# Expert gate and up matmuls with the weights stationary in blocks of 64 columns, and a ring slot given back in two parts

## The chip, the cores and the metric

One core of one Trainium2 chip runs the whole program. The metric is device time in microseconds (us), the median of several runs of one launch.

## The reference, cut to what matters

An encoder trunk of two layers on 512 tokens of width 1024, all in float32. Each layer ends in a mixture of experts, and that is where the change is:

```python
D_MODEL, SEQ, DEPTH = 1024, 512, 2
N_EXPERTS, EXPERT_DIM, TOP_K = 64, 256, 8
...
def moe_ffn(x, router_w, router_b, w_gate, w_up, w_down, sh_gate, sh_up, sh_down):
    ...
    def expert_block(args):
        toks, rw, e = args
        xb = x_pad[toks]
        hb = jax.nn.silu(xb @ w_gate[e]) * (xb @ w_up[e])
        return (hb @ w_down[e]) * rw[:, None].astype(xb.dtype)
    ...
    shared = (jax.nn.silu(xt @ sh_gate) * (xt @ sh_up)) @ sh_down
    return (routed + shared).reshape(B, S, D)
```

Each of the 64 experts of a layer has 3 MB of weights (gate and up 1024 x 256, down 256 x 1024), so the two layers read 403 MB of expert weights.

## The kernel before, in words

The program is written engine by engine, with semaphores between the engines. In a layer's expert stage every expert has room for NB = 96 tokens, and the 64 experts are taken one after the other, four ("a quad") to a turn of the loop.

**The ring.** Weights go through a ring of four slots in SBUF (SLOTS, line 51); expert n of a layer uses one slot, with gate, up and down side by side. SyncE issues the loads: load_expert (line 493) issues gate, up and down, all three on the slot's semaphore slot_full; load_experts (line 501) fills the four slots first, and then (line 511) waits for down_mm, so that expert n is loaded once the down matmuls of expert n - 4 are done.

**TensorE**, for expert n (expert_step, line 684): wait for the slot and for the gathered tokens; gate_up (line 656) with the tokens stationary (128 x 96, for each of 8 parts of the contraction) and 512 columns of gate and up streaming, into 96 partitions of PSUM bank 2; for six of the first eight experts one or two pieces of the shared expert (SHARED, line 55, eight pieces in all); down of expert n - 1 (line 671), four matmuls of 512 columns; turn_hidden (line 664), two transposes of the hidden activations into bank 3. A float32 matmul is two instructions in the trace, each with its own load of the stationary operand; a float32 transpose is one. Once in a quad slot_table (line 625) adds small bf16 matmuls.

**ScalarE** (expert_step, line 972): SiLU of the gate half, half of the output of expert n - 1, then the copy of the transposed hidden activations to SBUF (line 981). **VectorE** (line 1323): the product with the up half (line 1328), the 32x32 transposes of the tokens of expert n + 2 (line 1312), the slot tables, and the other half of the output of expert n - 1. **GpSimd** gathers tokens by indirect DMA for expert n + 4 (line 1555) and scatters the output of expert n with an add (line 1576), one scatter after the other.

What sets the order of the work is each engine's program order and these waits. The quads 2 to 14 of a layer are one loop in TensorE's program (line 705); the others are written out. Where other layers' weights go through the same ring, full_value (line 67) works out the count that a slot's semaphore must reach.

Of the kernel before, what the change touches and what calls it, by code (L numbers as in the profile page):

```python
# [12 lines left out]
ALU = mybir.AluOpType  # L13
ACT = mybir.ActivationFunctionType
# [4 lines left out]
D = 1024  # L19
T = 512  # L20
NT = T // P
NK = D // P
# [10 lines left out]
E = 64  # L33
FE = 256
FC = FE // P
# [10 lines left out]
NB = 96  # L46
# [3 lines left out]
BLOCKS = NB // 32  # L50
SLOTS = 4
SLOT = 3 * D * FE // P
PER_ITEM = 48

SHARED = {2: (0, 1), 3: (2,), 4: (3,), 5: (4,), 6: (5,), 7: (6, 7)}

IT_WIN, IT_DFT, IT_WOUT, IT_SH0 = 0, 2, 3, 5
IT_EXP = (6, 6 + E + 7)
# [4 lines left out]
def slot_of(item):  # L63
    return item % SLOTS


def full_value(item):

    return PER_ITEM * (item // SLOTS + 1)


def build(nc, t, out):

    with ExitStack() as ctx:
# [13 lines left out]
        ident = consts[:, 0:128]  # L88
# [32 lines left out]
        _, qkv_w, rot_w, qkT_w, aT_w, fw_w, gain_w, sm_w, tmp_w = carve(  # L121
            96, NT * QKV_WIDTH, NT * 640, 5 * T, 4 * T, 1024, 128, 96, 1280)
# [17 lines left out]
        _, uT_w, v_w, ws_w, wsT_w, bv_w, bs_w, bu_w = carve(96, CH * T, NT * D, D, D, D, D, CH)  # L140
# [10 lines left out]
        router = work[:, 12424:12424 + NK * E].rearrange("p (j e) -> p j e", j=NK)  # L151
        rb_w = work[:, 12936:12936 + E]
        (_, sc_w, sel_w, selm_w, rep_w, m8_w, g_w, cmp_w, rank_w, mask_w, tab_w, pe_w, pi_w,
         ix_w, ix4_w, place_w, sh_w, xgT_w, sil_w, h_w, hT_w, y_w) = carve(
            96, NT * E, NT * E, NT * E, NT * E, 256 + 32, 160, 3 * 256, NT * E, NT * E // 2,
            NT * E * 3, 4 * NT * NB // 2, 24 + 8, 4 * E + 16, BLOCKS * (E + 8), 4 * NB, 2 * D, 2 * NK * NB, 2 * FE, 2 * FE, 2 * FC * NB, 2 * D)
# [30 lines left out]
        sil = sil_w.rearrange("p (b f) -> p b f", b=2)  # L187
        hid = h_w.rearrange("p (b f) -> p b f", b=2)
# [10 lines left out]
        ps = ctx.enter_context(nc.psum_tensor("ps", [P, 8, 512], F32))  # L199
# [27 lines left out]
        def expert(slot):  # L227
            w = ring[:, slot, :]
            return (w[:, 0:2048].rearrange("p (j f) -> p j f", j=NK),
                    w[:, 2048:4096].rearrange("p (j f) -> p j f", j=NK),  # L230
                    w[:, 4096:6144].rearrange("p (c d) -> p c d", c=FC))


        x_in, const_in, bconst_in = [sem(f"x_in{tt}") for tt in range(NT)], sem("const_in"), sem("bconst_in")
        slot_full = [sem(f"slot_full{s}") for s in range(SLOTS)]
        lnp_in, small_in = sem("lnp_in"), sem("small_in")
        ln_stats, ln_std, ln_done = sem("ln_stats"), sem("ln_std"), sem("ln_done")
        perm_done = sem("perm_done")
# [29 lines left out]
        gu_mm, silu_done, h_done, h_tr, hT_done = (sem(n) for n in ("gu_mm", "silu_done", "h_done", "h_tr", "hT_done"))  # L268
# [178 lines left out]
        def _(sp):  # L447
# [42 lines left out]

            load_shared(IT_SH0, 0)

            def load_expert(l, e, slot):
                g, u, d = expert(slot)
# [3 lines left out]
                sp.dma_start(d, t["exp_w_down"][l, bass.ds(e, 1), :, :].rearrange("a (p c) d -> p (a c) d", c=FC))\  # L498
                    .then_inc(slot_full[slot], 16)

            def load_experts(l, frees):

                for u in range(SLOTS):
                    sp.wait_ge(*frees[u])
                    if u == SLOTS - 1:
                        sp.wait_ge(gathered[1], 16 * BLOCKS * (l * E // 4 + 1))
                    load_expert(l, u, slot_of(IT_EXP[l] + u))
                with sp.Fori(1, E // SLOTS) as i:
                    for u in range(SLOTS):

                        sp.wait_ge(down_mm, i * SLOTS + (l * E + u - SLOTS + 1))
                        load_expert(l, i * SLOTS + u, slot_of(IT_EXP[l] + u))

            load_experts(0, [(four_mm, 4), (wout_mm, NT), (wout_mm, NT), (shg_mm, 4)])

# [26 lines left out]
        def mm(o, lhsT, rhs, first, last):  # L542
            return nc.tensor.matmul(o, lhsT, rhs, start=first, stop=last)  # L543

        @block.tensor
        def _(pe):
# [35 lines left out]
            def moe(l):  # L582
# [61 lines left out]
                base = l * E  # L644
# [10 lines left out]

                def gate_up(n, u):

                    w = ring[:, slot_of(IT_EXP[l] + u), 0:4096].rearrange("p (a j f) -> p j a f", a=2, j=NK)
                    for j in range(NK):
                        ins = mm(ps[0:NB, 2, :].rearrange("p (a f) -> p a f", a=2), xgT[:, u % 2, j, :], w[:, j, :, :],  # L660
                                 j == 0, j == NK - 1)
                    ins.then_inc(gu_mm, 1)

                def turn_hidden(n, u):

                    pe.wait_ge(h_done, n + (base + 1))
                    for c in range(FC):
                        ins = nc.tensor.transpose(ps[:, 3, c * NB:(c + 1) * NB], hid[0:NB, u % 2, c::FC], ident[0:NB, 0:NB])  # L668
                    ins.then_inc(h_tr, 1)

                def down(n, u, first):

                    d = expert(slot_of(IT_EXP[l] + u))[2]
                    pe.wait_ge(hT_done, n + (base + 1))
                    if not first:
                        pe.wait_ge(y_dve, n + base)
                        pe.wait_ge(y_act, n + base)
                    for hf in range(2):
                        for c in range(FC):
                            ins = mm(ps[0:NB, 4 + hf, :], hT[:, u % 2, c, :], d[:, c, hf * 512:(hf + 1) * 512],  # L680
                                     c == 0, c == FC - 1)
                    ins.then_inc(down_mm, 1)

                def expert_step(n, u, first=False, second=False, shared=()):

                    slot = slot_of(IT_EXP[l] + u)

                    pe.wait_ge(slot_full[slot], (n - u) * (PER_ITEM // SLOTS) + full_value(IT_EXP[l] + u))
                    pe.wait_ge(xgT_done, n + (base + 1))
                    gate_up(n, u)  # L690
                    for k in shared:
                        shared_down(k)
                    if not first:
                        down(n - 1, (u - 1) % SLOTS, second)
                    turn_hidden(n, u)

                slot_table(1)
                pe.wait_ge(sh_silu, 2 * (l + 1))
# [211 lines left out]
        def _(act):  # L910
# [38 lines left out]
            def moe(l):  # L949
# [21 lines left out]

                def expert_step(n, u, first):
                    b = u % 2
                    act.wait_ge(gu_mm, n + (base + 1))
                    if not (first and u < 2):
                        act.wait_ge(h_done, n + (base - 1))
                    nc.scalar.activation(sil[0:NB, b, :], ps[0:NB, 2, 0:FE], ACT.Silu).then_inc(silu_done, 1)  # L977
                    if not (first and u == 0):
                        half_out(n - 1, 1 - b, first and u < 3)
                    act.wait_ge(h_tr, n + (base + 1))  # L980
                    nc.scalar.activation(hT[:, b, :, :], ps[:, 3, 0:FC * NB].rearrange("p (c s) -> p c s", c=FC), ACT.Copy)\
                        .then_inc(hT_done, 1)

                def quad(q, first):
                    act.wait_ge(idx_done, q + (l * QUADS + 1))
# [122 lines left out]
        def _(dve):  # L1108
# [64 lines left out]
            def moe(l):  # L1173
# [508 lines left out]
```

## Time and profile before

| | |
|---|---|
| runs | 2016.68 us median of 3 (2014.86 to 2017.67) |
| the profiled execution | 2017.64 us, of which its span is 2015.8 us |
| mean granted TensorE clock | 0.981 |
| TensorE busy | 1916.1 us (95%) |
| DMA | 531.69 MB, mean 264 GB/s |

The span runs from the first to the last instruction of the profiled execution; what the run's time holds beside it, 1.8 us, lies around it. Busy time of TensorE (PE) counts overlapping matmuls once, and its weight loads (PEld) are a separate row, since they run beside the matmuls. The DMA share is that of 16 DMA engines.

### The profile page before, as it was taken

How to read it: one execution, taken by the hardware profiler on the slowest of the kernel's cores; microseconds unless marked ns; L12 is line 12 of the kernel's file. 1: busy time of each engine (PE TensorE's matmuls, PEld its weight loads, DVE VectorE, ACT ScalarE, POOL GpSimd, SP SyncE). 2: the span in 40 equal slices, each digit the busy share in tenths (PEclk: the TensorE clock that was granted, in tenths of full speed). 3: DMA queues.
4: the chain of work that ended last, by engine and by line, in shares of the span. 5: the costliest groups of instructions: out<-in, count | busy, mean ns of one | idle time of the engine just before them, and what ended most of it. 6: DMA issues, size and time to landing. Idle time of an engine off the chain costs nothing.

```text
span 2015.8 us, 21350 instructions
## 1 busy us (share of the span) xinstructions
PE 1916.1 (95%) x5836; PEld 860.4 (43%) x5837; DVE 633.2 (31%) x1320; ACT 280.1 (14%) x585; POOL 678.4 (34%) x800
## 2 busy tenths in 40 slices
PE   6999989999999999999939999899999999999992
PEld 4576453444444444444324455344444444444430
DVE  4544352223222223222143146222232222232214
ACT  0144110111111111111102112011111111111110
POOL 0100014344444444444220000434445444444432
PEclk9999999999999999999969999999999999999996
DMA  6520046899999999999852124688999999999973
GB/s 268 151 105 1 32 187 249 287 346 334 339 348 344 342 350 325 334 347 337 300 173 90 56 105 167 223 297 313 349 339 350 339 338 344 346 342 347 337 271 99
DMA packets 102781, 531.69 MB, mean 264 GB/s; under 512 B 19484, under 2 KB 21276, under 8 KB 52816
## 3 DMA queue, kind: packets, MB, share of 16 engines
q1 hardware_dynamic: 65808, 435.58, 57.4%
q0 software_dynamic: 31568, 81.34, 15.8%
q10 hardware_dynamic: 5360, 14.20, 2.0%
q8 instruction: 25, 0.41, 0.1%
q14 instruction: 20, 0.16, 0.0%
HBM read 492.15 MB, written 49.61 MB: 269 GB/s over the span
## 4 chain that ended last, share of the span: by engine, by line
PE 94%; DMA 2%; DVE 2%; issue 1%; ACTq 0%; POOL 0%; POOLq 0%; ACT 0%; SPq 0%; DVEq 0%
PE ps L543 90%; PE ps L668 1%; DMA sum<-work 1%; PE ps L806 1%; PE ps L558 1%; DVE xres L1127 1%; DMA xperm<-tokens,work 0%; DMA lnp<-in_ln_in_b 0%; DVE work L1116 0%; DVE xres L1130 0%; DMA xperm<-sum 0%; POOL xperm L1555 0%; ACTq L998 0%; POOL xres L1599 0%; POOLq L1530 0%
## 5 line engine op out<-in xcount | busy, mean ns | idle before, releaser
L543 PE MATMUL ps<-ring,work 128*96 128x512 f32 (+1 forms) x3200 | 1402.0, 594 | 11.4 <-DVE work L1312 9.8
L543 PEld LDWEIGHTS ps<-ring,work 128*96 128x96 f32 (+1 forms) x3200 | 521.2, 166 | 794.7 <-issue 790.2
L1555 POOL DMA_INDIRECT xperm<-tokens,work x384 | 406.1, 1058 | 198.5 <-POOL work L1550 109.2
L1576 POOL DMA_INDIRECT sum<-work x128 | 188.8, 1475 | 599.8 <-issue 599.8
L1328 DVE TENSOR_TENSOR work<-work,ps 96x256 f32<-96x256 f32 x128 | 53.4, 417 | 868.4 <-ACT work L977 868.4
L977 ACT ACTIVATE work<-ps 96x256 f32<-96x256 f32 x128 | 48.7, 380 | 861.1 <-PE ps L543 849.1
L543 PE MATMUL ps<-ring,xT 128*128 128x512 f32 (+1 forms) x384 | 156.1, 565 | 0.3 <-DVE xT L1468 0.3
L1320 DVE TENSOR_SCALAR work<-ps,work 96x512 f32<-96x512 f32 x128 | 95.5, 746 | 168.7 <-PE ps L543 168.6
L969 ACT ACTIVATE work<-ps,work 96x512 f32<-96x512 f32 x128 | 87.5, 683 | 435.9 <-PE ps L543 435.9
L543 PE MATMUL ps<-xT,ring 128*128 128x512 f32 (+2 forms) x352 | 139.9, 555 | 0.0
L1523 POOL DMA_DIRECT2D tokens<-xperm x8 | 4.5, 558 | 394.5 <-ACT xperm L930 394.5
L1312 DVE STREAM_TRANSPOSE work<-xperm 128x768 f32<-128x768 f32 x128 | 123.9, 968 | 11.2 <-DMA xperm<-tokens,work 11.2
L543 PE MATMUL ps<-work 128*96 (+4 forms) x928 | 107.1, 252 | 0.0
L543 PEld LDWEIGHTS ps<-ring,xT 128*128 128x128 f32 x384 | 73.3, 194 | 76.0 <-issue 73.9
L1550 POOL COPY work<-work 128x3 int32 (+1 forms) x128 | 81.1, 633 | 59.9 <-DVE work L1285 59.9
L543 PEld LDWEIGHTS ps<-xT,ring 128*128 128x128 f32 x352 | 64.8, 193 | 68.7 <-issue 65.0
L543 PEld LDWEIGHTS ps<-work 128*96 128x96 bf16 (+1 forms) x928 | 81.9, 155 | 6.7 <-issue 4.1
L668 PEld LDWEIGHTS ps<-consts,work 96*128 96x128 f32 x256 | 50.0, 196 | 66.6 <-issue 62.9
L1257 DVE TENSOR_TENSOR work<-work,consts 128x384 bf16<-128x384 f32 x128 | 66.4, 526 | 1.3 <-issue 0.3
L558 PE MATMUL ps<-consts,xres 128*128 128x128 f32 x128 | 20.4, 311 | 45.9 <-DVE xres L1130 45.9
L668 PE MATMUL ps<-consts,work 96*128 96x96 f32 x256 | 46.8, 263 | 2.0 <-DVE work L1328 2.0
L558 PEld LDWEIGHTS ps<-consts,xres 128*128 128x128 f32 x128 | 18.8, 197 | 51.7 <-DVE xres L1130 31.6
(136 smaller groups left out, 743.0 us busy)
## 6 DMA issues: line engine op xcount, KB each, us to landing
ring<-in_exp_w_gate SPq DMA_DIRECT2D x128, 1024.0 KB, 6.5
ring<-in_exp_w_up SPq DMA_DIRECT2D x128, 1024.0 KB, 8.8
ring<-in_exp_w_down SPq DMA_DIRECT2D x128, 1024.0 KB, 12.6
xperm<-tokens,work POOLq DMA_INDIRECT x384, 5.6
ring<-in_o_w_in SPq DMA_DIRECT2D x8, 768.0 KB, 6.5
sum<-work POOLq DMA_DIRECT2D x8, 512.0 KB, 9.7
tokens<-xperm POOLq DMA_DIRECT2D x8, 512.0 KB, 2.9
xperm<-sum ACTq DMA_DIRECT2D x8, 512.0 KB, 5.3
```

Source lines behind the costliest of these rows:

```text
L543: return nc.tensor.matmul(o, lhsT, rhs, start=first, stop=last)
L558: ins = nc.tensor.transpose(ps[:, 4 + (2 * tt + hf) % 4, k * P:(k + 1) * P], xres[:, tt, j::NK], ident)
L668: ins = nc.tensor.transpose(ps[:, 3, c * NB:(c + 1) * NB], hid[0:NB, u % 2, c::FC], ident[0:NB, 0:NB])
L969: nc.scalar.activation(ysb[0:NB, b, 512:1024], ps[0:NB, 5, :], ACT.Copy, scale=w_slot[0:NB, bass.ds(m, 1)]).then_inc(y_act, 1)
L977: nc.scalar.activation(sil[0:NB, b, :], ps[0:NB, 2, 0:FE], ACT.Silu).then_inc(silu_done, 1)
L1257: nc.vector.tensor_tensor(pick[:, b, :, :], bc(rankm[:, :, bass.ds(e, 1)], [P, NT, NB]), bc(iota.unsqueeze(1), [P, NT, NB]), ALU.is_equal) ...
L1312: nc.vector.transpose(xgT[:, b, :, :].rearrange("p j (k s) -> p k j s", s=32), xg[:, u, :, :].rearrange("p k (j f) -> p k j f", f=32)).the ...
L1320: nc.vector.tensor_scalar(ysb[0:NB, b, 0:512], ps[0:NB, 4, :], w_slot[0:NB, bass.ds(m, 1)], None, ALU.mult)\
L1328: nc.vector.tensor_tensor(hid[0:NB, b, :], sil[0:NB, b, :], ps[0:NB, 2, FE:2 * FE], ALU.mult).then_inc(h_done, 1)
L1550: pool.tensor_copy(idx4_cur[:, BLOCKS * u:BLOCKS * (u + 1)], idx4_tab[:, bass.ds(n * BLOCKS, BLOCKS)]).then_inc(idx_cp, 1)
L1555: pool.indirect_dma_start(out=xg[0:rows, u, k, :], out_offset=None, in_=xs[l].rearrange("t (a c) -> (t a) c", a=4), in_offset=bass.Indirec ...
L1576: by_rows(n, ROW_STEPS, ROW_STEPS[1:], lambda rows: pool.indirect_dma_start(out=acc[l], out_offset=bass.IndirectOffsetOnAxis(ap=idx_cur[0: ...
```

## The change

Gate and up turn round: a block of 64 weight columns is now stationary and the 96 tokens stream. The columns of a matrix are taken as c, c + 2, c + 4, ... (c = 0, 1), 64 of them for partitions 0 to 63 of the output and 64 for partitions 64 to 127, in turn. The hidden activations so come out already transposed, and the transposes, their buffer and ScalarE's copy go. Gate goes to bank 2 and up to bank 3, each with a semaphore of its own; the next expert's gate and up wait for the product (h_done) in the place of separate buffers. A slot has a second semaphore for its down part: gate and up are loaded again as soon as the up matmuls of expert n - 4 are done, and the down part of expert n - 1 behind them, once the down matmuls of expert n - 5 are done.

```diff
-    return PER_ITEM * (item // SLOTS + 1)
+    return sum(32 if is_expert(k) else PER_ITEM for k in range(slot_of(item), item + 1, SLOTS))
...
+        down_full = [sem(f"down_full{s}") for s in range(SLOTS)]
...
-                with sp.Fori(1, E // SLOTS) as i:
+                    load_gate_up(l, u, slot_of(IT_EXP[l] + u))
+                    load_down(l, u, slot_of(IT_EXP[l] + u))
+
+                def refill(n, u, down=True):
+
+                    sp.wait_ge(u_mm_e, n + (l * E - SLOTS + 1))
+                    load_gate_up(l, n, slot_of(IT_EXP[l] + u))
+                    if down:
+                        sp.wait_ge(down_mm, n + (l * E - SLOTS))
+                        load_down(l, n - 1, slot_of(IT_EXP[l] + u - 1))
+
+                for u in range(SLOTS):
+                    refill(SLOTS + u, u, u > 0)
+                with sp.Fori(2, E // SLOTS) as i:
                     for u in range(SLOTS):
-
-                        sp.wait_ge(down_mm, i * SLOTS + (l * E + u - SLOTS + 1))
-                        load_expert(l, i * SLOTS + u, slot_of(IT_EXP[l] + u))
+                        refill(i * SLOTS + u, u)
...
                 def gate_up(n, u):
 
-                    w = ring[:, slot_of(IT_EXP[l] + u), 0:4096].rearrange("p (a j f) -> p j a f", a=2, j=NK)
-                    for j in range(NK):
-                        ins = mm(ps[0:NB, 2, :].rearrange("p (a f) -> p a f", a=2), xgT[:, u % 2, j, :], w[:, j, :, :],
-                                 j == 0, j == NK - 1)
-                    ins.then_inc(gu_mm, 1)
-
-                def turn_hidden(n, u):
-
-                    pe.wait_ge(h_done, n + (base + 1))
-                    for c in range(FC):
-                        ins = nc.tensor.transpose(ps[:, 3, c * NB:(c + 1) * NB], hid[0:NB, u % 2, c::FC], ident[0:NB, 0:NB])
-                    ins.then_inc(h_tr, 1)
+                    for bank, w in ((2, expert(slot_of(IT_EXP[l] + u))[0]), (3, expert(slot_of(IT_EXP[l] + u))[1])):
+                        for c in range(FC):
+                            for j in range(NK):
+                                for half in range(2):
+                                    ins = mm(ps[64 * half:64 * half + 64, bank, c * NB:(c + 1) * NB],
+                                             w[:, j, 128 * half + c:128 * half + 128:FC], xgT[:, u % 2, j, :],
+                                             j == 0, j == NK - 1)
+                        ins.then_inc(g_mm if bank == 2 else u_mm_e, 1)
...
+                    pe.wait_ge(down_full[slot_of(IT_EXP[l] + u)], (n - u) * 4 + 16 * (l * E // SLOTS + 1))
                     pe.wait_ge(h_done, n + (base + 1))
...
+                    if not first:
+                        pe.wait_ge(h_done, n + base)
                     gate_up(n, u)
                     for k in shared:
                         shared_down(k)
                     if not first:
                         down(n - 1, (u - 1) % SLOTS, second)
-                    turn_hidden(n, u)
...
-                    nc.scalar.activation(sil[0:NB, b, :], ps[0:NB, 2, 0:FE], ACT.Silu).then_inc(silu_done, 1)
+                    nc.scalar.activation(sil[:, b, :], ps[:, 2, 0:FC * NB], ACT.Silu).then_inc(silu_done, 1)
                     if not (first and u == 0):
                         half_out(n - 1, 1 - b, first and u < 3)
-                    act.wait_ge(h_tr, n + (base + 1))
-                    nc.scalar.activation(hT[:, b, :, :], ps[:, 3, 0:FC * NB].rearrange("p (c s) -> p c s", c=FC), ACT.Copy)\
-                        .then_inc(hT_done, 1)
...
                     dve.wait_ge(silu_done, n + (base + 1))
+                    dve.wait_ge(u_mm_e, n + (base + 1))
                     if not (first and u < 2):
-                        dve.wait_ge(h_tr, n + (base - 1))
-                    nc.vector.tensor_tensor(hid[0:NB, b, :], sil[0:NB, b, :], ps[0:NB, 2, FE:2 * FE], ALU.mult).then_inc(h_done, 1)
+                        dve.wait_ge(down_mm, n + (base - 1))
+                    nc.vector.tensor_tensor(hT[:, b, :, :], sil[:, b, :].rearrange("p (c s) -> p c s", c=FC),
+                                            ps[:, 3, 0:FC * NB].rearrange("p (c s) -> p c s", c=FC), ALU.mult).then_inc(h_done, 1)
```

## Rows read from the trace of the kernel before

**Rows 1.** The page, part 1: TensorE's busy time, share of the span, instructions.

```profile
PE 1916.1 (95%) x5836; PEld 860.4 (43%) x5837; DVE 633.2 (31%) x1320; ACT 280.1 (14%) x585; POOL 678.4 (34%) x800
```

**Rows 2.** Busy time in two stretches: us, engines, granted clock, DMA share, GB/s.

```profile
300.83:995.80 694.97, 693.98 (x1943) 283.12 (x1944) 183.72 (x372) 79.42 (x187) 309.52 (x370) 1.00 0.94 329
...
420.00:960.00 540.00, 540.00 (x1538) 220.69 (x1537) 143.92 (x293) 63.68 (x149) 248.95 (x298) 1.00 0.98 341
```

**Rows 3.** TensorE in order of time, 910 to 933 us: start, us, instructions.

```profile
910.27 10.46 PE L543 MATMUL ps<-ring,work 128*96 128x512 f32 x24
920.57 0.36 PE L668 MATMUL ps<-consts,work 96*128 96x96 f32 x2
920.77 0.84 PE L543 MATMUL ps<-work 128*96 x16
921.47 0.81 PE L543 MATMUL ps<-work,tok_all 128*128 128x384 bf16 x4
922.12 10.46 PE L543 MATMUL ps<-ring,work 128*96 128x512 f32 x24
```

**Rows 4.** DMA queues (packets, MB, share) and issues (us to landing), 420 to 960 us.

```profile
q1 hardware_dynamic: 21488, 156.52, 77.7%
q0 software_dynamic: 11072, 27.47, 20.0%
...
ring<-in_exp_w_up SPq DMA_DIRECT2D x50, 1024.0 KB, 9.0
ring<-in_exp_w_down SPq DMA_DIRECT2D x50, 1024.0 KB, 12.9
...
sum<-work POOLq DMA_INDIRECT x50, 8.7
```

**Rows 5.** TensorE's small tiles in order of time: matmuls, then weight loads.

```profile
225.62 1.04 PE L558 MATMUL ps<-consts,xres 128*128 128x128 f32 x8
...
255.73 5.47 PE L543 MATMUL ps<-work,xT 128*128 128x64 f32 x48
...
255.62 0.86 PEld L543 LDWEIGHTS ps<-work,xT 128*128 128x128 f32 x7
...
269.84 1.02 PEld L543 LDWEIGHTS ps<-xT,ring 128*128 128x128 f32 x8
```

**Rows 6.** The page, part 5: expert matmuls and a weight load, means in ns.

```profile
L543 PE MATMUL ps<-ring,work 128*96 128x512 f32 (+1 forms) x3200 | 1402.0, 594 | 11.4 <-DVE work L1312 9.8
...
L543 PEld LDWEIGHTS ps<-ring,xT 128*128 128x128 f32 x384 | 73.3, 194 | 76.0 <-issue 73.9
```

**Rows 7.** TensorE in order of time, 140 to 143 us, in the attention.

```profile
140.16 2.06 PE L543 MATMUL ps<-work 128*128 128x64 f32 x10
142.15 0.66 PE L806 MATMUL ps<-consts,work 128*128 128x128 f32 x4
```

**Rows 8.** The page, part 5: SiLU of the gate half, product with the up half.

```profile
L1328 DVE TENSOR_TENSOR work<-work,ps 96x256 f32<-96x256 f32 x128 | 53.4, 417 | 868.4 <-ACT work L977 868.4
L977 ACT ACTIVATE work<-ps 96x256 f32<-96x256 f32 x128 | 48.7, 380 | 861.1 <-PE ps L543 849.1
```

**Rows 9.** TensorE in order of time: first expert and last down, layers 0 and 1.

```profile
300.83 9.71 PE L543 MATMUL ps<-ring,work 128*96 128x512 f32 x16 [4.85 <-DVE work L1312]
...
1007.09 3.67 PE L543 MATMUL ps<-ring,work 128*96 128x512 f32 x8 [0.79 <-ACT work L981]
...
1973.82 3.67 PE L543 MATMUL ps<-ring,work 128*96 128x512 f32 x8 [0.79 <-ACT work L981]
```

**Rows 10.** SyncE's issues in order of time: gate of experts 3 and 4, layer 0.

```profile
302.18 0.33 SPq L496 DMA_DIRECT2D ring<-in_exp_w_gate  x1
...
322.50 0.35 SPq L496 DMA_DIRECT2D ring<-in_exp_w_gate  x1
```

**Rows 11.** The page, part 3: instruction packets over the whole span.

```profile
q8 instruction: 25, 0.41, 0.1%
```

**Rows 12.** Busy time, 299 to 306 us: engines, granted clock, DMA share, GB/s.

```profile
299.30:306.10 6.80, 5.27 (x7) 1.88 (x8) 1.96 (x2) 0.00 (x0) 4.44 (x6) 0.50 0.51 160
```

More of the change, by code:

```diff
@@ L53 @@
 PER_ITEM = 48
+GU_STEP = 32 // SLOTS
 SHARED = {2: (0, 1), 3: (2,), 4: (3,), 5: (4,), 6: (5,), 7: (6, 7)}
@@ L64, in slot_of, with is_expert @@
     return item % SLOTS
+def is_expert(item):
+    return any(first <= item < first + E for first in IT_EXP)
 def full_value(item):
-    return PER_ITEM * (item // SLOTS + 1)
+    return sum(32 if is_expert(k) else PER_ITEM for k in range(slot_of(item), item + 1, SLOTS))
 def build(nc, t, out):
@@ L153, in build @@
         (_, sc_w, sel_w, selm_w, rep_w, m8_w, g_w, cmp_w, rank_w, mask_w, tab_w, pe_w, pi_w,
-         ix_w, ix4_w, place_w, sh_w, xgT_w, sil_w, h_w, hT_w, y_w) = carve(
+         ix_w, ix4_w, place_w, sh_w, xgT_w, sil_w, hT_w, y_w) = carve(
             96, NT * E, NT * E, NT * E, NT * E, 256 + 32, 160, 3 * 256, NT * E, NT * E // 2,
-            NT * E * 3, 4 * NT * NB // 2, 24 + 8, 4 * E + 16, BLOCKS * (E + 8), 4 * NB, 2 * D, 2 * NK * NB, 2 * FE, 2 * FE, 2 * FC * NB, 2 * D)
+            NT * E * 3, 4 * NT * NB // 2, 24 + 8, 4 * E + 16, BLOCKS * (E + 8), 4 * NB, 2 * D, 2 * NK * NB, 2 * FC * NB, 2 * FC * NB, 2 * D)
         scores, sel, selm, rep = (w.rearrange("p (t e) -> p t e", t=NT) for w in (sc_w, sel_w, selm_w, rep_w))
@@ L186, in build @@
         xgT = xgT_w.rearrange("p (b j s) -> p b j s", b=2, j=NK)
-        sil = sil_w.rearrange("p (b f) -> p b f", b=2)
-        hid = h_w.rearrange("p (b f) -> p b f", b=2)
+        sil = sil_w[:, 0:2 * FC * NB].rearrange("p (b f) -> p b f", b=2)
         hT = hT_w.rearrange("p (b c s) -> p b c s", b=2, c=FC)
@@ L267, in build @@
         xgT_done = sem("xgT_done")
-        gu_mm, silu_done, h_done, h_tr, hT_done = (sem(n) for n in ("gu_mm", "silu_done", "h_done", "h_tr", "hT_done"))
+        g_mm, u_mm_e, silu_done, h_done = (sem(n) for n in ("g_mm", "u_mm_e", "silu_done", "h_done"))
         down_mm, y_dve, y_act = sem("down_mm"), sem("y_dve"), sem("y_act")
@@ L491, in _, with load_gate_up @@
             load_shared(IT_SH0, 0)
-            def load_expert(l, e, slot):
-                g, u, d = expert(slot)
+            def load_gate_up(l, e, slot):
+                g, u, _ = expert(slot)
                 for dst, name in ((g, "exp_w_gate"), (u, "exp_w_up")):
@@ L497, in load_expert, with load_down @@
                         .then_inc(slot_full[slot], 16)
-                sp.dma_start(d, t["exp_w_down"][l, bass.ds(e, 1), :, :].rearrange("a (p c) d -> p (a c) d", c=FC))\
-                    .then_inc(slot_full[slot], 16)
+            def load_down(l, e, slot):
+                sp.dma_start(expert(slot)[2], t["exp_w_down"][l, bass.ds(e, 1), :, :].rearrange("a (p c) d -> p (a c) d", c=FC))\
+                    .then_inc(down_full[slot], 16)
             def load_experts(l, frees):
@@ L506, in load_experts @@
                         sp.wait_ge(gathered[1], 16 * BLOCKS * (l * E // 4 + 1))
-                    load_expert(l, u, slot_of(IT_EXP[l] + u))
-                with sp.Fori(1, E // SLOTS) as i:
+                    load_gate_up(l, u, slot_of(IT_EXP[l] + u))
[9 more added lines that the diff above has]
+                with sp.Fori(2, E // SLOTS) as i:
                     for u in range(SLOTS):
-                        sp.wait_ge(down_mm, i * SLOTS + (l * E + u - SLOTS + 1))
-                        load_expert(l, i * SLOTS + u, slot_of(IT_EXP[l] + u))
+                        refill(i * SLOTS + u, u)
+                sp.wait_ge(down_mm, (l + 1) * E - SLOTS)
+                load_down(l, E - 1, slot_of(IT_EXP[l] + SLOTS - 1))
             load_experts(0, [(four_mm, 4), (wout_mm, NT), (wout_mm, NT), (shg_mm, 4)])
@@ L656, in gate_up @@
                 def gate_up(n, u):
-                    w = ring[:, slot_of(IT_EXP[l] + u), 0:4096].rearrange("p (a j f) -> p j a f", a=2, j=NK)
-                    for j in range(NK):
-                        ins = mm(ps[0:NB, 2, :].rearrange("p (a f) -> p a f", a=2), xgT[:, u % 2, j, :], w[:, j, :, :],
-                                 j == 0, j == NK - 1)
-                    ins.then_inc(gu_mm, 1)
-                def turn_hidden(n, u):
-                    pe.wait_ge(h_done, n + (base + 1))
-                    for c in range(FC):
-                        ins = nc.tensor.transpose(ps[:, 3, c * NB:(c + 1) * NB], hid[0:NB, u % 2, c::FC], ident[0:NB, 0:NB])
-                    ins.then_inc(h_tr, 1)
+                    for bank, w in ((2, expert(slot_of(IT_EXP[l] + u))[0]), (3, expert(slot_of(IT_EXP[l] + u))[1])):
[6 more added lines that the diff above has]
+                        ins.then_inc(g_mm if bank == 2 else u_mm_e, 1)
                 def down(n, u, first):
                     d = expert(slot_of(IT_EXP[l] + u))[2]
-                    pe.wait_ge(hT_done, n + (base + 1))
+                    pe.wait_ge(down_full[slot_of(IT_EXP[l] + u)], (n - u) * 4 + 16 * (l * E // SLOTS + 1))
+                    pe.wait_ge(h_done, n + (base + 1))
                     if not first:
@@ L686, in expert_step @@
                     slot = slot_of(IT_EXP[l] + u)
-                    pe.wait_ge(slot_full[slot], (n - u) * (PER_ITEM // SLOTS) + full_value(IT_EXP[l] + u))
+                    pe.wait_ge(slot_full[slot], (n - u) * GU_STEP + full_value(IT_EXP[l] + u))
                     pe.wait_ge(xgT_done, n + (base + 1))
+                    if not first:
+                        pe.wait_ge(h_done, n + base)
                     gate_up(n, u)
@@ L973, in expert_step @@
                     b = u % 2
-                    act.wait_ge(gu_mm, n + (base + 1))
+                    act.wait_ge(g_mm, n + (base + 1))
                     if not (first and u < 2):
                         act.wait_ge(h_done, n + (base - 1))
-                    nc.scalar.activation(sil[0:NB, b, :], ps[0:NB, 2, 0:FE], ACT.Silu).then_inc(silu_done, 1)
+                    nc.scalar.activation(sil[:, b, :], ps[:, 2, 0:FC * NB], ACT.Silu).then_inc(silu_done, 1)
                     if not (first and u == 0):
                         half_out(n - 1, 1 - b, first and u < 3)
-                    act.wait_ge(h_tr, n + (base + 1))
-                    nc.scalar.activation(hT[:, b, :, :], ps[:, 3, 0:FC * NB].rearrange("p (c s) -> p c s", c=FC), ACT.Copy)\
-                        .then_inc(hT_done, 1)
                 def quad(q, first):
```

## The prediction

> **What bounds the kernel now.** I read the page's busy shares first, then the busy time by stretch, TensorE's own order of time in one quad, the DMA queues of the same stretch, and last the short matmuls outside the stage. TensorE is busy 95% of the span [rows 1] and without a gap from 420 to 960 us [rows 2], so at first sight every nanosecond taken from it counts. The reader is to see a second thing there: in that stretch the DMA share is 0.98 and the rate 341 GB/s [rows 2], with 77.7% on the weight queue and 20.0% on the gathers and scatters [rows 4]. Two resources are full at once.
>
> One quad gives TensorE's pace. The 24 instructions of an expert take 10.30 us, 0.429 each; the transposes leave 0.20 before the next expert's first matmul, so the period is 10.50 us; once in four experts the slot table adds 1.35 [rows 3]. The mean is 43.35 / 4 = 10.84 us an expert, of which gate and up are 16 x 0.429 = 6.86. DMA works 0.977 of that: 10.59 us an expert. Whatever TensorE gains, DMA lets the loop gain little; the other gain is where DMA is not yet full. The stage's first matmul stands at 300.8 and the last one ends at 1010.8 [rows 9], 710 us; 64 x 10.84 and eight shared pieces of four instructions (13.7) make 707.5, so the pace explains the stage.
>
> **TensorE after the change.** Gate and up become 2 x 2 x 8 x 2 = 64 matmuls, 128 instructions, each with its own load of 64 columns and 96 columns streaming. No row shows two halves of the columns at work, so I bound an instruction by the short ones. Streaming: 512 columns cost 0.429; eight of 128 take 1.04, and less the 0.165 by which a matmul's bar outlasts its share (0.594 - 0.429) that is 0.109 [rows 5, 6]; on the line between, 96 columns cost 0.083. Loading: 128 columns with unit step pace a stream of short matmuls at (0.86 - 0.19) / 6 = 0.112, with step 2 at (1.02 - 0.19) / 7 = 0.118 [rows 5, 6]; 64 with step 2 would be 0.059. The shortest pair of load and matmul in the rows is 0.70 / 16 = 0.044 [rows 3]. So three values: 0.083 if the halves only follow one another (10.6 us for gate and up), 0.059 if their streams overlap but one path loads both (7.5), 0.045 if both overlap, since half of 0.083 is 0.042 and no pair came faster than 0.044 (5.8). Two halves share no column of the array, no weights and no output partition, and loads already lie wholly under other matmuls (48 matmuls with 128-column loads take 5.47, 0.11 each, the load alone [rows 5]), so I take 0.045, 5.76 us; the other two stay as ends.
>
> Beside it: down stays 8 x 0.429 = 3.43; the slot table 0.34 an expert; the transposes' 0.20 goes. Going from full-array to half-array matmuls and back is bounded by the attention, which alternates full and half rows: eight 64-column instructions (0.90) and two of 512 (0.86) fill 1.76 of the 1.99 us between two groups, so a round trip costs at most 0.24, waits included [rows 7]. The Trainium skill, TensorEngine Tiling (Array Packing), Key Properties, says that a change of the tiling mode drains the engine. That agrees in kind with the row; with no drain the sum would be 0.24 us an expert lower, which the DMA bound below swallows. TensorE: 5.76 + 3.43 + 0.34 + 0.24 = 9.77 us against 10.84, 69 us in 64 experts if it stood alone.
>
> **The other edits.** ScalarE's copy goes and the SiLU (0.380) and the product (0.417) work on 192 columns in place of 256 [rows 8]; product and SiLU follow the up matmuls while TensorE does the down matmuls of the expert before (3.43), so the new wait of gate and up for the product costs nothing. If that cover were gone, some 0.8 us of latency would stand before each expert, with all of TensorE's queue behind it. For expert 1 it is gone, as no down stands there: 1 us a layer, against the 0.98 us wait that the transposes had there; even. VectorE's new wait for the up matmuls holds the token transposes and an output half behind it, needed an expert later: nothing. SyncE issues the same 192 transfers in a layer; its waits follow TensorE's order (up of n - 4, then down of n - 5 right behind), so the gate of the next expert isn't held by the down part before it. GpSimd's scatters go one at a time and land after 8.7 us [rows 4], below the new pace: they come next if DMA gets out of the way, no sooner.
>
> **The split slot** moves the first refill. Before, expert 3's load is issued at 302.2 and expert 4's only at 322.5, after down of expert 0 [rows 10]; now it goes after the up matmuls of expert 0, some 9 us after 300.8 (the first 5 us run at a granted 0.50, the 1.2 GHz level [rows 12]). DMA then has work from 302 without a hole.
>
> **The sum.** TensorE alone would need 64 x 9.77 + 13.7 + 3 = 642 us, to 943. DMA has 61 experts from 302.2. An expert costs it between 10.59 (every engine full all the time) and 10.84 (today's pace, where the queue also never empties); I take 10.70: 652.7, to 954.9. The down part lands 13.8 us after the gate was issued (12.9 + 0.9 of issue), 3.2 more than its 10.6; I take 2 of those as latency: 957. The up part lands some 4.3 earlier [rows 4], so the last gate and up end 1.5 after it, then two down groups, 7.0: 965.4 against 1010.8. That is 45 us a layer; the second layer ends its stage by the same rows [rows 9]. Outside nothing changes. 2017.6 of the profiled execution (0.05% above the median) less 91: **1927 us**, with DMA as the bound and TensorE waiting for slots. By 10.59 it is 1914, by 10.84 1944; up to 0.048 an instruction changes nothing, at 0.050 it is about 1961. Own range 1905 to 1980.
>
> **Rivals.** A measurement here tells 0.2%, 4 us.
>
> *One path loads both halves.* The decisive point is (10.84 - 4.01) / 128 = 0.0534 us an instruction; each further ns costs 128 x 128 = 16.4 us. At 0.059 with step 2 the time is 2017.6 + 92 = 2110, at 0.056 2060. For it: in the rows a short matmul is paced by its load and every load takes its turn. Against it: the halves are different columns. TensorE then stays 100% busy and DMA falls below 0.95. Chance 0.21.
>
> *The halves don't overlap*, so the change doesn't do what it says: 0.083 gives 2017.6 + 486 = 2500. For it: in this trace no two matmuls' streams overlap. Chance 0.13.
>
> *Code loading.* The instruction queue carries 25 packets of 16 KB in the whole run and none from 420 to 960 us [rows 11, 4]: the loop stays on chip. Of TensorE's 11,673 matmuls and loads [rows 1], 24 repeated turns of the loop, 248 each, leave about 5,700 that had to be fetched once, some 230 to a packet (an estimate). The body grows to 4 x 272 + 40 = 1,128, so every turn would fetch four or five packets, and the jump back must wait for one. Price of a jump between 0 (the engine still has the last down matmuls, 3.4 us, queued) and 5 us. 24 jumps at 4 us are 96 us, of which the spare 42.8 - 39.1 = 3.7 us a quad hides nearly all: 1935. If the pause is long enough to cost the clock, as 4.85 us was before the first expert, with 1.2 GHz granted for 6.8 us [rows 9, 12], each adds 3.4: up to 2015. The Trainium skill, Runtime: NRT & Kernel Launch, Instruction fetch mechanics, says that a taken branch out of the two-page window stalls for a fetch, and gives TensorE a larger store of 128 KiB, in which this loop would fit. That the old loop fetches nothing agrees with both. Chance 0.11, half of it within the forecast's range.
>
> **How the numbers follow.** Overlap as forecast 0.55, the rivals 0.21, 0.13, 0.11. Faster: 0.55, and 0.04 of code loading; slower: 0.21, 0.13, 0.04; within 4 us: 0.03. The range reaches from 1905 into the loading rival, 2140, and leaves out the serial halves and the worst of the loads, under 2 in 10.
>
> **What would show it.** Right: 128x96 matmuls starting some 0.042 to 0.048 apart; TensorE idle 5 to 10% of the loop, its waits ended by weight DMA; DMA share 0.98 from the first experts on; quads of 42.8 us. Wrong: starts 0.056 or 0.083 apart with TensorE full; gaps once a quad with instruction packets beside them; a lower clock inside the loop.

## The result and the profile after

The changed kernel takes **1896.07 us** (median of 4 runs, 1892.24 to 1904.48) against 2016.31 us before: the ratio is 0.9409, 95% interval 0.9392 to 0.9425. The forecast was 1927, with a range that began at 1905. The profiled execution took 1904.48 us, the longest of the four, and its span is 1902.6 us.

The page's busy shares and DMA queues of the changed kernel (DVE is VectorE, ACT ScalarE, POOL GpSimd):

```profile
PE 1756.8 (92%) x19916; PEld 1191.4 (63%) x19917; DVE 630.8 (33%) x1320; ACT 245.7 (13%) x457; POOL 667.1 (35%) x800
...
q1 hardware_dynamic: 65808, 435.58, 57.1%
q0 software_dynamic: 31568, 81.34, 17.5%
...
q8 instruction: 52, 0.85, 0.2%
```

TensorE, 95% busy before [rows 1], has 92% of a shorter span; GpSimd and VectorE do what they did. The busy time by stretch of the changed kernel, in the columns of [rows 2]; the first two stretches lie inside the expert stage of layers 0 and 1, the third is 6.8 us that begin inside a pause of TensorE:

```profile
420.00:900.00 480.00, 459.76 (x6655) 333.87 (x6652) 136.20 (x283) 47.77 (x95) 232.67 (x283) 0.97 0.98 366
1350.00:1800.00 450.00, 433.98 (x6326) 317.32 (x6323) 128.63 (x266) 45.38 (x90) 220.81 (x267) 0.97 1.00 370
...
628.00:634.80 6.80, 4.82 (x46) 3.87 (x48) 2.08 (x3) 0.00 (x0) 3.24 (x5) 0.50 1.02 379
```

The first thing to see stands in the last two columns. The DMA share is 0.98 as it was before, but the rate is 366 GB/s instead of 341 [rows 2]. At an equal busy share 7% more bytes went through in the same time: the share was no measure of what the engines could still take. The second is that TensorE is no longer full: 459.76 of 480 us.

TensorE in order of time in one quad of the changed kernel (start, us, instructions, in brackets the idle time before and what ended it):

```profile
606.78 5.51 PE L562 MATMUL ps<-work,ring 128*64 128x96 f32 x128
612.22 3.67 PE L562 MATMUL ps<-ring,work 128*96 128x512 f32 x8
615.82 5.51 PE L562 MATMUL ps<-work,ring 128*64 128x96 f32 x128
621.25 3.67 PE L562 MATMUL ps<-ring,work 128*96 128x512 f32 x8
624.77 0.66 PE L562 MATMUL ps<-work 128*96 x12
629.98 0.61 PE L562 MATMUL ps<-work 128*96 x4 [4.55 <-DVE work L1271]
630.45 1.44 PE L562 MATMUL ps<-work,tok_all 128*128 128x384 bf16 x4
631.82 6.96 PE L562 MATMUL ps<-work,ring 128*64 128x96 f32 x128
638.70 3.67 PE L562 MATMUL ps<-ring,work 128*96 128x512 f32 x8
```

How long one instruction of gate and up lasts by itself, from 420 to 900 us (count, shortest, median and longest ns of one, first and last start):

```profile
L562 PE MATMUL ps<-work,ring x6031: 246/246/423, 419.8 to 900.0; 128*64 128x96 f32 x195
```

The 128 instructions of gate and up last 5.51 us, with the 0.25 of the last one: (5.51 - 0.25) / 127 = 0.0414 from start to start, on average. In the single records of the trace they start in twos, 0.007 us apart, and such a two comes every 0.083 us. An expert repeats after 615.82 - 606.78 = 9.04 us where nothing stops it; with 1.35 for the slot table once in four that is 9.38. But here the slot table waits 4.55 us for VectorE, and the gate and up behind it take 6.96 us instead of 5.51: TensorE had been idle for 2.6 us when the stretch of 6.8 us shown above began, at a granted clock of 0.50 (the 1.2 GHz level), and the first 3 us of gate and up lie in it.

What the engines waited for from 420 to 900 us in the changed kernel (us in total, times, longest; "issue" stands for idle time whose end the profile puts down to nothing):

```profile
POOL sum L1592 <- issue: 176.0, 48, 4.8
...
DVE work L1326 <- DMA xperm<-tokens,work: 95.3, 35, 6.6
...
PE ps L562 <- DVE work L1271: 20.2, 7, 4.5
```

No wait of TensorE is ended by a weight transfer. Its 20.2 us are the slot table, which needs VectorE's masks (L1271); in VectorE's program these stand behind the token transposes (L1326), before which it waited 95.3 us for gathered tokens. The gathers are issued by GpSimd, whose queue also holds the scatters (L1592). So the trail leads to GpSimd. Its scatters in the same stretch, as the tile `sum` shows them (count, shortest, median and longest ns of one, first and last start):

```profile
L1592 POOL DMA_INDIRECT sum<-work x48: 1466/1474/1497, 421.3 to 899.4; - x48
```

and of the kernel before:

```profile
L1576 POOL DMA_INDIRECT sum<-work x44: 1467/1475/1498, 426.5 to 892.9; - x44
```

One scatter belongs to one expert, so this row gives the pace of the loop: (892.9 - 426.5) / 43 = **10.85 us before**, (899.4 - 421.3) / 47 = **10.17 us after**, not the 9.38 that TensorE alone would need. The DMA issues of the changed kernel, 420 to 900 us (median us to landing last):

```profile
q1 hardware_dynamic: 20555, 149.67, 76.5%
q0 software_dynamic: 10485, 25.93, 21.8%
q8 instruction: 1, 0.02, 0.0%
...
sum<-work POOLq DMA_INDIRECT x48, 8.3
```

Scatter n may start only when n - 1 has landed (the wait on `scattered[1 - b]` ahead of it). A landing takes 8.3 us; 10.17 - 8.3 = 1.9 us are left between a landing and the next issue. The single records show the same: from a landing to the next scatter the median is 1.89 us. The view of the tile `sum` says who waited for a scatter to land (us, times), in the changed kernel:

```profile
  POOL sum L1592: 168.8, 45
```

and in the kernel before:

```profile
  POOL sum L1576: 145.9, 36
```

So 45 of the 48 scatters waited for the one before them. Before the change 36 of 44 did, with TensorE full: there a landing took 8.7 us [rows 4] and the rest 10.85 - 8.7 = 2.15 at most.

### The profile page after: what moved, and what is told of

It reads as the page before. It is cut to its first block and busy times, and to the rows that moved or that the text cites. A ratio compares the mean times of both kernels' runs of the same rounds, so it can differ in the third digit from the quotient of the medians.

```text
span 1902.6 us, 49680 instructions
## 1 busy us (share of the span) xinstructions
PE 1756.8 (92%) x19916; PEld 1191.4 (63%) x19917; DVE 630.8 (33%) x1320; ACT 245.7 (13%) x457; POOL 667.1 (35%) x800
## 5 line engine op out<-in xcount | busy, mean ns | idle before, releaser
L562 PEld LDWEIGHTS ps<-work,ring 128*64 128x64 f32 x16384 | 701.3, 142 | 99.6 <-issue 93.3
L562 PE MATMUL ps<-work,ring 128*64 128x96 f32 x16384 | 725.1, 251 | 11.2 <-DVE work L1326 10.0
L562 PE MATMUL ps<-ring,work 128*96 128x512 f32 (+1 forms) x1152 | 526.3, 601 | 4.6 <-DVE work L1334 3.2
L1571 POOL DMA_INDIRECT xperm<-tokens,work x384 | 396.5, 1033 | 198.3 <-POOL work L1566 109.3
L1592 POOL DMA_INDIRECT sum<-work x128 | 188.7, 1474 | 501.1 <-issue 476.5
L562 PEld LDWEIGHTS ps<-ring,work 128*96 128x96 f32 (+1 forms) x1152 | 182.0, 166 | 260.5 <-issue 246.4
L1343 DVE TENSOR_TENSOR work<-work,ps 128x192 f32<-128x192 f32 x128 | 45.3, 354 | 589.1 <-PE ps L562 454.6
L1326 DVE STREAM_TRANSPOSE work<-xperm 128x768 f32<-128x768 f32 x128 | 125.0, 977 | 234.8 <-DMA xperm<-tokens,work 234.6
L562 PE MATMUL ps<-work 128*96 (+4 forms) x928 | 113.7, 254 | 36.3 <-DVE work L1271 36.2
L562 PEld LDWEIGHTS ps<-work 128*96 128x96 bf16 (+1 forms) x928 | 87.4, 155 | 60.4 <-issue 57.6
L994 ACT ACTIVATE work<-ps 128x192 f32<-128x192 f32 x128 | 42.4, 331 | 408.6 <-PE ps L562 408.6
L1271 DVE TENSOR_TENSOR work<-work,consts 128x384 bf16<-128x384 f32 x128 | 67.3, 533 | 0.1
```

The source lines that it names most:

```text
L994: nc.scalar.activation(sil[:, b, :], ps[:, 2, 0:FC * NB], ACT.Silu).then_inc(silu_done, 1)
L1271: nc.vector.tensor_tensor(pick[:, b, :, :], bc(rankm[:, :, bass.ds(e, 1)], [P, NT, NB]), bc(iota.unsqueeze(1), [P, NT, NB]), ALU.is_equal) ...
L1326: nc.vector.transpose(xgT[:, b, :, :].rearrange("p j (k s) -> p k j s", s=32), xg[:, u, :, :].rearrange("p k (j f) -> p k j f", f=32)).the ...
L1343: nc.vector.tensor_tensor(hT[:, b, :, :], sil[:, b, :].rearrange("p (c s) -> p c s", c=FC), ps[:, 3, 0:FC * NB].rearrange("p (c s) -> p c ...
L1571: pool.indirect_dma_start(out=xg[0:rows, u, k, :], out_offset=None, in_=xs[l].rearrange("t (a c) -> (t a) c", a=4), in_offset=bass.Indirec ...
L1592: by_rows(n, ROW_STEPS, ROW_STEPS[1:], lambda rows: pool.indirect_dma_start(out=acc[l], out_offset=bass.IndirectOffsetOnAxis(ap=idx_cur[0: ...
```

## Experiments

The theory after the traces: **GpSimd's chain sets the pace**, one scatter after another, 8.3 us of landing and 1.9 us of GpSimd's own work in between (it waits, then reads the expert's row count from a table, then branches on it, then issues). The rivals: the DMA engines are full at 366 GB/s, so nothing but fewer bytes helps; or VectorE's order is what holds TensorE up.

All ratios are to the kernel before.

| kernel | us | ratio, 95% interval |
|---|---|---|
| the change | 1896.07 | 0.9409 (0.9392 to 0.9425) |
| halves in a row | 2264.45 | one run |
| blocks of 128 columns | 2074.02 | one run |
| slot given back whole | 1881.20 | 0.9350 (0.9319 to 0.9382) |
| split slot alone, on before | 2016.08 | 1.000 (0.999 to 1.001) |
| row count read ahead of the wait | 1837.54 | 0.9113 (0.9098 to 0.9128) |
| count and branches ahead of the wait | 1828.10 | 0.9069 (0.9054 to 0.9084) |
| VectorE's masks first | 1883.21 | 0.9335 (0.9319 to 0.9351) |
| masks first, count and branches ahead | 1828.48 | 0.9071 (0.9056 to 0.9086) |
| count and branches ahead, slot whole | 1844.34 | 0.9145 (0.9130 to 0.9160) |
| count and branches ahead, on before | 2010.78 | 0.9975 (0.9964 to 0.9987) |

**Do the halves work at the same time?** The same 128 instructions, but all eight row blocks on one half of the columns before the other half begins:

```diff
                         for c in range(FC):
-                            for j in range(NK):
-                                for half in range(2):
+                            for half in range(2):
+                                for j in range(NK):
```

> The changed kernel with one edit: the eight parts of the contraction run on one half before the other half gets its eight, so that consecutive instructions hit the same half. Theory: the gain comes from the two halves' streams overlapping, and starts are kept in order; then 15 of 16 instructions can't overlap any more and cost the 0.083 us of a 96-column stream, gate and up take 10 to 10.6 us in place of 5.3, an expert 14 us, the run 2350 to 2520 us. Rival: the loads of 64 columns are what paces it (0.042 each), and the order of the halves does not matter: 1890 to 1910 us. Rival in between: loads of 0.059 on one half: about 2080 us.

Its TensorE in order of time:

```profile
605.47 8.91 PE L562 MATMUL ps<-work,ring 128*64 128x96 f32 x128
614.31 3.67 PE L562 MATMUL ps<-ring,work 128*96 128x512 f32 x8
```

2264.45 us. The 128 instructions take (8.91 - 0.25) / 127 = 0.068 us each, where the alternating order takes 0.0414. It missed the theory's range by some 85 us, but lies further from the rivals' figures: the order of the halves is worth 0.027 us an instruction. The single records show what the theory had right and what not. Six in ten starts lie 0.082 to 0.083 us behind the one before, the theory's price of a stream that overlaps with no other; but of the 16 instructions in a row on one half not 15 pay it, since around each change of half some seven starts lie closer. With the halves in turn a two takes the same 0.083, so the second instruction of each two costs next to nothing. The Trainium skill, TensorEngine Tiling (Array Packing), Key Properties, says that different tiles of the array can load and multiply in parallel; the twos, whose weight loads start 0.007 us apart as their matmuls do, agree, for two halves of the columns.

**Is it the halves, or the turned product?** The second kernel uses the whole array, 64 instructions with 128 columns:

```diff
-                                for half in range(2):
-                                    ins = mm(ps[64 * half:64 * half + 64, bank, c * NB:(c + 1) * NB],
-                                             w[:, j, 128 * half + c:128 * half + 128:FC], xgT[:, u % 2, j, :],
+                                ins = mm(ps[:, bank, c * NB:(c + 1) * NB], w[:, j, c::FC], xgT[:, u % 2, j, :],
...
```

> The changed kernel with the weights stationary in blocks of 128 columns over the whole array, 64 instructions for gate and up in place of 128; everything else as changed. Theory: without two halves nothing overlaps but a load with a stream, and a load of 128 columns with step 2 paces at 0.118 us: 7.5 us for gate and up, 11.3 us an expert with down and the slot table and no change of mode: 2030 to 2080 us, slower than the kernel before. Rival (turning the operands round, without transposes, is the gain, and the halves add little): below 1950 us.

Its TensorE in order of time:

```profile
607.26 7.67 PE L562 MATMUL ps<-work,ring 128*128 128x96 f32 x64
614.77 3.60 PE L562 MATMUL ps<-ring,work 128*96 128x512 f32 x8
```

2074.02 us, as the theory said: (614.77 - 607.26) / 64 = 0.117 each, the price of a load of 128 columns with step 2 that the prediction took from [rows 5, 6] as 0.118. Turning gate and up round without the halves loses; the halves are the gain.

**The split slot.** Undone in the changed kernel (the diff), and put alone into the kernel before:

```diff
-                for u in range(SLOTS):
-                    refill(SLOTS + u, u, u > 0)
-                with sp.Fori(2, E // SLOTS) as i:
+                with sp.Fori(1, E // SLOTS) as i:
                     for u in range(SLOTS):
-                        refill(i * SLOTS + u, u)
-                sp.wait_ge(down_mm, (l + 1) * E - SLOTS)
-                load_down(l, E - 1, slot_of(IT_EXP[l] + SLOTS - 1))
+                        sp.wait_ge(down_mm, i * SLOTS + (l * E + u - SLOTS + 1))
+                        load_gate_up(l, i * SLOTS + u, slot_of(IT_EXP[l] + u))
+                        load_down(l, i * SLOTS + u, slot_of(IT_EXP[l] + u))
```

> The changed kernel with a ring slot given back whole, after the down matmuls, as before (the loads of gate, up and down issued together); matmuls as changed. Theory (in the loop GpSimd's chain of scatters sets the pace, 8.1 us from issue to landing and 1.9 until the next issue, and the weights land long before they are used): the loop keeps 10.1 us an expert; the run is 1890 to 1915 us. Rival (the weight transfers set the pace, and the early refill is what let them run from the first expert on): each layer loses the 10 us by which refills come later, and some more in the loop: 1915 to 1970 us.

> The kernel before with only the second part of the change: gate and up of a slot are loaded again after the gate and up matmuls, down after the down matmuls, each with its own semaphore; matmuls as before. Theory: TensorE is full at 10.84 us an expert and no load is late, so nothing changes: 2010 to 2020 us. Rival (the split is worth something by itself, or the earlier loads crowd the gathers and scatters): over 0.4% away from 2016 us, either way.

The split alone does nothing to the kernel before (2016.08). Undone in the changed kernel it gives 1881.20: between the medians the split costs some 15 us, though the slowest of its four runs (1893.33) lies above the fastest of the changed kernel (1892.24). The scatters with whole slots, 420 to 900 us:

```profile
L1590 POOL DMA_INDIRECT sum<-work x49: 1466/1474/1497, 423.2 to 890.5; - x49
```

and their DMA issues, with the median us to landing last:

```profile
sum<-work POOLq DMA_INDIRECT x49, 7.8
```

The pace is (890.5 - 423.2) / 48 = 9.74, and 7.8 of landing leaves the same 1.9. So the 0.43 us come from scatters that land earlier. In the second layer, from 1350 to 1800 us, the same rows give less: 9.96 in place of 10.09. Why they land earlier, beside as many weight bytes per expert, these runs do not settle.

**The chain.** The row count is read before GpSimd's waits, and in the second kernel, whose diff this is, the branches stand before the last wait too, so that only the issue follows a landing:

```diff
+                    count = rows_of(n)
                     pool.wait_ge(row_cp, n + (base + 1))
...
-                    if not (first and u == 0):
-                        pool.wait_ge(scattered[1 - b], (n - u) * 8 + (16 * ((u + 1) // 2) + 16 * (l * E // 2)))
                     pool.sem_inc(pool_tick, 1)
-                    by_rows(n, ROW_STEPS, ROW_STEPS[1:], lambda rows: pool.indirect_dma_start(
+                    def move(rows):
+                        if not (first and u == 0):
+                            pool.wait_ge(scattered[1 - b], (n - u) * 8 + (16 * ((u + 1) // 2) + 16 * (l * E // 2)))
+                        pool.sem_inc(pool_tick, 1)
+                        pool.indirect_dma_start(
...
+                    by_rows(n, ROW_STEPS, ROW_STEPS[1:], move, count)
```

> The changed kernel with one edit on GpSimd: the number of rows of a scatter is read into a register before the waits that precede the scatter, not between the last wait and the scatter; some 0.6 us of the 1.9 us between the landing of a scatter and the issue of the next. No DMA, no matmul changes. Theory (the chain of scatters sets the loop's pace): 9.5 to 9.6 us an expert in place of 10.15, some 0.5 us in about 110 experts: 1835 to 1860 us. Rival (the DMA engines are full and set the pace): the scatter then takes 0.6 us longer to land, and the time stays at 1890 to 1905 us. Rival (TensorE with its pauses at the slot table and the half clock after them sets the pace): unchanged too.

> As the run before, and the branches on the number of rows are taken ahead of the wait for the scatter before as well (the wait stands in each branch): 1.0 us or less left between landing and issue. Theory (chain of scatters): the pace falls to TensorE's own 9.4 us, or to what DMA needs, 9.7: 1800 to 1845 us. Rival (DMA full): unchanged, 1890 to 1905 us, with a longer time from issue to landing.

1837.54 and 1828.10 us, both inside what the chain theory gave. No byte was saved, so the rival of full DMA engines falls. The scatters of the first kernel, 420 to 900 us:

```profile
L1598 POOL DMA_INDIRECT sum<-work x51: 1466/1476/1497, 420.2 to 891.8; - x51
```

and of the second:

```profile
L1602 POOL DMA_INDIRECT sum<-work x51: 1432/1474/1497, 428.1 to 896.3; - x51
```

The pace is 471.6 / 50 = 9.43, then 468.2 / 50 = 9.36: TensorE's own 9.38. The second kernel's busy time in that stretch, in the columns of [rows 2]:

```profile
420.00:900.00 480.00, 480.00 (x7188) 348.08 (x7185) 142.74 (x295) 51.66 (x102) 248.02 (x303) 1.00 1.02 387
```

and what its GpSimd waited for there at the scatter:

```profile
POOL sum L1602 <- issue: 83.2, 27, 4.1
...
POOL sum L1602 <- DMA sum<-work: 68.4, 24, 7.6
```

TensorE has no gap, the clock is 1.00, and the same transfers run at 387 GB/s. 24 of GpSimd's 51 waits at the scatter now end with a landing, with nothing between it and the issue. In the first kernel the median from a landing to the next scatter is 1.3 us in the single records, where it was 1.89: moved work, not less work, made the pace shorter.

**VectorE's order.** The masks and the slot-table work go ahead of the token transposes, alone and with the chain edit:

```diff
+                    between()
                     if turn:
                         turn_tokens(n + 2, (u + 2) % SLOTS, b)
-                    between()
```

> The changed kernel with one edit on VectorE: the work of the slot tables (the masks that TensorE's slot table waits for) goes ahead of the token transposes, which wait for gathered tokens; VectorE takes its instructions in order, and TensorE paused 3.6 to 4.6 us in every second quad behind this wait and then had the 1.2 GHz clock for 6.8 us. Theory (chain of scatters sets the pace): the pauses at the slot table go, others come elsewhere; the time changes by less than 15 us (1880 to 1900). Rival (TensorE's pauses and the clock set the pace): 9.4 us an expert, 1810 to 1850 us.

> The edits of the two runs before together: the scatter's count and branches ahead of its waits on GpSimd, the masks ahead of the token transposes on VectorE. Theory: with the chain short the masks no longer wait long, so this equals the run with the branches ahead within 15 us: 1795 to 1845 us. If both bounds are real, it is faster than either alone by more than 15 us.

Alone it gives 1883.21, 13 us. Its busy time in the stretch, in the columns of [rows 2], and its scatters:

```profile
420.00:900.00 480.00, 461.13 (x6934) 334.87 (x6932) 137.62 (x287) 49.64 (x98) 238.91 (x290) 1.00 1.02 379
...
L1592 POOL DMA_INDIRECT sum<-work x49: 1466/1475/1832, 422.5 to 898.8; - x49
```

The clock is back at 1.00, and still an expert takes (898.8 - 422.5) / 48 = 9.92 us. On top of the chain edit the new order gives nothing (1828.48 beside 1828.10). The order of VectorE's work was where the chain's delay reached TensorE, not where it arose.

**Both edits crossed.**

> Theory (with the scatter chain out of the way TensorE is the bound at some 9.39 us an expert, 37.6 a quad; the split slot gave only an earlier first refill and smaller, later transfers): within 0.4% of the version with the branches ahead and the split slot, 1821 to 1836 us, TensorE again without a gap from 420 to 900 us. Rival (whole slots keep the DMA queues calmer in general, which was worth 13 us to the changed kernel): below 1820. Rival (at TensorE's own pace the whole slot comes free too late, as weights now are needed every 9.4 us): above 1840, with TensorE's waits ended by the weight transfers.

1844.34: the theory's range is missed, and the last rival's figures hold. With whole slots TensorE waits for weights, as its waits from 1350 to 1700 us show:

```profile
PE ps L560 <- DMA ring<-in_exp_w_up: 8.1, 14, 1.1
```

The same view of the kernel with the split slot shows no wait. Over the whole run such waits make 13.8 us (23 of them) against 1.8 (2), 12 of the 16 us between the two kernels. So the split slot does matter, but only once TensorE sets the pace; under the scatter chain it cost 15.

> The kernel before with the scatter's count and branches read ahead of its wait, and nothing else. Theory (before, TensorE set the pace with 10.84 us an expert and the scatter chain, some 10.7, lay just under it): no change, 2012 to 2018 us. Rival (before, the chain was the bound already and TensorE's full bars hide its waits): 1990 or less.

2010.78 us, 5.8 under before and just below the range. Its scatters, 420 to 900 us:

```profile
L1586 POOL DMA_INDIRECT sum<-work x44: 1466/1474/1497, 423.6 to 890.9; - x44
```

467.3 / 43 = 10.87 against 10.85: the loop's pace is the same, so before the change TensorE set it and the chain lay under it. What gained the 5.8 us is not shown. The profiled execution is 3.4 us shorter than the one before the change, and its rows put this outside the loop: its first expert starts at 299.81 in place of 300.83, and TensorE's pause behind the first stage is 26.54 us in place of 27.55.

## Why the prediction missed

The direction held, and the time fell 9 us below the range: 31 us faster than the number. By the prediction's steps:

- **The overlap of the halves**, the step with the most chance on it: taken as 0.045 us an instruction, measured 0.0414. *One path loads both* and *no overlap* fall: loads and matmuls of the two halves start together, and a two takes the 0.083 that the prediction had for one stream. In the sum that is 128 x 0.0036 = 0.46 us an expert.
- **Going to half-array tiles and back**: at most 0.24 us; measured 9.04 - 128 x 0.0414 - 3.43 = 0.31. With the slot table's 0.34 TensorE needs 9.38 instead of 9.77. The kernel with the branches ahead runs at that pace with TensorE full.
- **The DMA bound is the step that failed.** "An expert costs it between 10.59 (every engine full all the time) and 10.84 ...; I take 10.70" read a price off a busy share. The floor of 10.59 doesn't exist: experts passed every 10.17 us at the same share of 0.98, and every 9.36 at 1.02. The 61 x 10.70 of the sum is 61 x 0.53 = 32 us a layer above the measured pace. That the miss is smaller is luck: with 10.17 the sum would end at 933, but what sets the pace is another chain, which starts 17 us later and is longer.
- **The scatters** were named and dismissed: "land after 8.7 us [rows 4], below the new pace: they come next if DMA gets out of the way, no sooner". The chain's period is not its landing time; between a landing and the next issue lie 1.9 us of GpSimd's work. Before the change the two made some 10.6, so the chain was nearly as tight as TensorE, and it took over as soon as TensorE was faster. The stage is then 64 scatters long: the first starts at 319.6 us and the last at 964.4, (964.4 - 319.6) / 63 = 10.23 each. TensorE ends at 954.0, where the sum had 965.4: 11 us a layer, the 22 us by which the profiled execution lies under the number. The median is 8 us lower still.
- **TensorE idle 5 to 10% of the loop with waits ended by weight DMA**: it is idle 20.2 of 480 us, 4.2%, and the waits end with VectorE. A lower clock inside the loop, which the prediction named as a sign of being wrong, comes on top: at half speed for 6% of 480 us TensorE loses some 14 us. Idle and clock make 34 of the 480 - 47.2 x 9.38 = 37 us by which the stretch is longer than TensorE's own work.
- **Code loading** falls: one instruction packet from 420 to 900 us, in some dozen turns of the loop of about 1,100 instructions. The estimate of four or five packets a turn was wrong. The Trainium skill, Runtime: NRT & Kernel Launch, Instruction fetch mechanics, gives TensorE a store of 128 KiB, in which this loop fits; the one packet agrees with that, and not with a fetch at every jump out of a two-page window.
- **The split slot** as an early refill worth time: under the scatter chain it cost some 15 us instead.
- **The covers of the short waits** (product, SiLU) held: once the chain is gone, TensorE has no gap in 480 us.

What stays open is why whole slots let scatters land earlier under the chain, and what the chain edit gains outside the loop of the kernel before.

## What to carry to other kernels

A DMA share near 1 did not tell here that no more bytes would go through; price a DMA bound by a stretch that shows a higher rate, or keep a wide range below it. Where transfers are chained by a wait, take the period from the spacing of their issues, not from the landing time: what the issuing engine does between a landing and the next issue belongs to the chain, and what doesn't depend on the landing can be moved ahead of the wait. After a change that frees the bound, rank every other period within a tenth of it, and try the change's parts again once the new bound is gone, as their signs can turn.

## What the runs showed that was not expected

- The DMA share was 0.98 at 341 GB/s before [rows 2], 0.98 at 366 after, and 1.02 at 387 with the chain shortened.
- During a pause of 4.55 us at the slot table the granted clock fell to 0.50 and stayed there for 6.8 us; the gate and up behind it took 6.96 us instead of 5.51.
- With the halves in turn, instructions with 64 columns start in twos every 0.083 us, 0.0414 each; with 16 in a row on one half they take 0.068 each: the order alone is worth 8.91 - 5.51 = 3.4 us an expert.
